# Mixture of experts: rows picked through tables in device memory instead of by matrix products

**Profile.** The page is one execution under the profiler, slowest core; times in us unless marked ns, Lnnn a source line. Parts: engine busy times, 40 slices in busy tenths (PEclk is TensorE's granted clock), DMA queues, the critical chain, the costliest instruction groups (busy, mean ns, idle before and its releaser), DMA issues.

```text
span 2219.0 us, 31081 instructions
## 1 busy us (share of the span) xinstructions
PE 2171.2 (98%) x12554; PEld 1908.7 (86%) x12554; DVE 1771.5 (80%) x2312; ACT 1376.4 (62%) x1785; POOL 30.3 (1%) x14
## 2 busy tenths in 40 slices
PE   7999999999999999999999999989999999999999
PEld 6989999888888888888888888879899998889997
DVE  4776657669899999999898999977777768768776
ACT  4554536558777787777777877747554445454443
POOL 0010002000000000000000000000000000000000
PEclk9999999989999999999999999998999999999999
DMA  8445654549999999999999999925346555226553
GB/s 281 143 134 190 205 176 138 178 163 390 348 365 381 347 365 349 366 351 357 354 353 361 360 366 346 370 86 160 119 145 205 182 181 165 94 96 209 182 182 117
DMA packets 280167, 546.65 MB, mean 246 GB/s; under 512 B 8524, under 2 KB 113616, under 8 KB 279888
## 3 DMA queue, kind: packets, MB, share of 16 engines
q1 hardware_dynamic: 276800, 535.33, 68.9%
q10 hardware_dynamic: 3040, 8.72, 1.1%
q0 software_dynamic: 176, 0.53, 0.1%
HBM read 543.49 MB, written 1.05 MB: 245 GB/s over the span
## 4 chain that ended last, share of the span: by engine, by line
PE 91%; DVE 5%; DMA 1%; ACT 1%; issue 1%; SPq 0%; DVEq 0%; ACTq 0%
PE psum L416 19%; PE psum L418 19%; PE psum L417 19%; PE psum L410 9%; PE psum L411 8%; PE psum L412 8%; PE psum L1756 1%; DVE wl L399 1%; PE psum L1780 1%; DMA raw<-in_w_in 1%; PE psum L1769 1%; PE psum L879 0%; PE psum L2566 0%; PE psum L670 0%; PE psum L2499 0%
## 5 line engine op out<-in xcount | busy, mean ns | idle before, releaser
L399 DVE TENSOR_TENSOR wl<-raw,wh 128x1024 fp32r<-128x1024 f32 x640 | 769.6, 1230 | 176.9 <-ACT wh L391 172.1
L391 ACT ACTIVATE wh<-raw 128x1024 fp32r<-128x1024 f32 x640 | 660.2, 1050 | 279.2 <-PE psum L412 130.9
L399 DVE TENSOR_TENSOR wl<-arena,wh 128x1024 fp32r<-128x1024 f32 x384 | 457.9, 1221 | 32.8 <-ACT wh L391 24.3
L410 PE MATMUL psum<-xh,wh 128*128 128x256 f32 x1600 | 460.2, 288 | 4.0 <-DVE wl L399 1.7
L391 ACT ACTIVATE wh<-arena 128x1024 fp32r<-128x1024 f32 x384 | 404.6, 1062 | 93.7 <-PE psum L418 93.7
L411 PE MATMUL psum<-xl,wh 128*128 128x256 f32 x1600 | 456.0, 285 | 0.0
L412 PE MATMUL psum<-xh,wl 128*128 128x256 f32 x1600 | 455.8, 285 | 0.0
L416 PE MATMUL psum<-wh,xh 128*128 128x512 f32 (+1 forms) x1136 | 447.9, 394 | 0.6 <-DVE wl L399 0.2
L418 PE MATMUL psum<-wh,xl 128*128 128x512 f32 (+1 forms) x1136 | 441.9, 389 | 0.0
L417 PE MATMUL psum<-wl,xh 128*128 128x512 f32 (+1 forms) x1136 | 441.1, 388 | 0.0
L410 PEld LDWEIGHTS psum<-xh,wh 128*128 128x128 f32 x1600 | 310.5, 194 | 11.0 <-DVE wl L399 2.5
(11 more groups left out here) (388 smaller groups left out, 1671.0 us busy)
## 6 DMA issues: line engine op xcount, KB each, us to landing
arena<-in_moe_g SPq DMA_DIRECT2D x72, 1024.0 KB, 7.2
arena<-in_moe_u SPq DMA_DIRECT2D x72, 1024.0 KB, 7.6
raw<-in_moe_d SPq DMA_DIRECT2D x64, 1024.0 KB, 7.4
arena<-in_moe_d SPq DMA_DIRECT2D x48, 1024.0 KB, 7.0
raw<-in_ff_up SPq DMA_DIRECT2D x48, 1024.0 KB, 5.1
raw<-in_moe_g SPq DMA_DIRECT2D x40, 1024.0 KB, 7.5
raw<-in_moe_u SPq DMA_DIRECT2D x40, 1024.0 KB, 7.2
raw<-in_ff_down SPq DMA_DIRECT2D x24, 1024.0 KB, 4.9
```

What stands on the lines that cost most here:

```text
L391: A.activation(unit(s, i)[0], raw_half(s, i), ACT.Copy).then_inc(*s.w_hi.tick(i))
L399: V.tensor_tensor(lo, raw_half(s, i), hi.bitcast(F), SUB).then_inc(*s.w_lo.tick(i))
L410: T.matmul(ps, wh, x[0][:, k, :], start=k == 0, stop=False)
```

**Starting point.**

- time, median of 3 runs: 2213.02 us (2211.51 to 2218.23)
- the profiled execution's own time: 2220.78 us
- its span: 2219.0 us
- TensorE busy: 98% of the span
- VectorE busy: 80%
- ScalarE busy: 62%
- GpSimd busy: 1%
- granted TensorE clock, mean: 0.986
- read from device memory: 543.49 MB
- written to it: 1.05 MB

**Task.**

```python
def moe_swiglu(x, router, wg, wu, wd):
    xf = x.reshape(b * s, d)                      # 256 x 1024
    logits = (xf @ router).astype(jnp.float32)    # 256 x 8
    top_v, top_i = lax.top_k(logits, TOP_K)       # TOP_K = 2
    gates = jax.nn.softmax(top_v, axis=-1)
    dense_g = jnp.sum(jax.nn.one_hot(top_i, N_EXPERTS, dtype=jnp.float32) * gates[..., None], axis=1)
    y = jnp.zeros_like(xf)
    for e in range(N_EXPERTS):
        y = y + dense_g[:, e:e + 1] * swiglu(xf, wg[e], wu[e], wd[e])   # wg, wu 1024 x 3584, wd 3584 x 1024
    return y.reshape(b, s, d)

x = layer_norm(DN_ALPHA * x + f, ln2_g[l], ln2_b[l])   # f = moe_swiglu(...)
```

**Change tried.** Two tables are made in device memory: `token_rows`, with 128 rows for each expert and a spare part, and `expert_rows`, with 128 result rows for each of the first seven experts. During the dense feed-forward stage GpSimd copies input rows to the parts of experts 1 to 7 in seven transfers, each behind a piece of that stage, so that no row is read unwritten. During expert 0 VectorE works out where each token's row goes (`dve_places`), and GpSimd sends the rows of X there in four indirect transfers. The rows of experts 1 to 7 are then loaded from the table and turned by transposes. Expert 0 is still gathered by products.

Experts 0 to 6 don't multiply by the gate in `hidden`. ScalarE copies their results out of PSUM in f32, GpSimd stores them, and during expert 7 four indirect transfers fetch each token's two result rows, which VectorE multiplies by the gates and adds. Expert 7 is scattered by products as before. The second pass (`more`) stays with products. The last transposes of an expert, `turn(e, 6)`, move from behind `down(e, 5)` to the middle of it.

```diff
+    XD = nc.dram_tensor("token_rows", (1536, 1024), F, kind="Internal").ap()
+    YD = nc.dram_tensor("expert_rows", (896, 1024), F, kind="Internal").ap()
+    PIX, GEFF = SC[:, 1016:1017], SC[:, 908:912]
+    XS, YS, G0 = flat(XT[:, 0:4, :]), flat(XT[:, 4:8, :]), ar(4608, 1024)
+    BACK = [G0, XS, YS, G0]
+    def dve_places():
...
+        V.tensor_copy(IDX[:, 0:4], to).then_inc(*dve.tick())
+        V.tensor_copy(IDX[:, 4:8], back).then_inc(*dve.tick("mo.idx"))
+
+    def pool_rows():
+        for e in range(1, 8):
+            G.wait_ge(*dve.of(f"f0.hl{e}"))
+            G.dma_start(XD[128 * e:128 * e + 128, :], d["x"][128 * (e % 2):128 * (e % 2) + 128, :]).then_inc(*filled.tick("all"))
+
+    def pool_experts():
+        G.wait_ge(*filled.of("all"))
+        G.wait_ge(*dve.of("mo.idx"))
+        for n in range(4):
+            G.indirect_dma_start(out=XD, out_offset=bass.IndirectOffsetOnAxis(ap=IDX[:, n:n + 1], axis=0),
+                                 in_=X[:, n % 2, :], in_offset=None).then_inc(*sent.tick("all"))
+        G.wait_ge(*sent.of("all"))
+        for e in range(1, 8):
+            if e > 1:
+                G.wait_ge(*pe.of(f"xe{e - 1}.1"))
+            G.dma_start(XS, XD[128 * e:128 * e + 128, :]).then_inc(*rows_in.tick(e))
+            G.wait_ge(*act.of(f"y{e - 1}.1"))
+            G.dma_start(YD[128 * e - 128:128 * e, :], YS).then_inc(*rows_out.tick(e - 1))
+        G.wait_ge(*rows_out.of(6))
+        for n in range(4):
...
+            G.indirect_dma_start(out=BACK[n], out_offset=None, in_=YD,
+                                 in_offset=bass.IndirectOffsetOnAxis(ap=IDX[:, 4 + n:5 + n], axis=0)
+                                 ).then_inc(*back_in[n].tick(n))
+    def by_matrix(s, e):
+        return s is more or e == 7
...
+            if s is main and e:
+                T.wait_ge(*rows_in.of(e))
+                for k in range(4):
+                    i = T.transpose(to[:, k * CAP:(k + 1) * CAP], XS[:, (4 * b + k) * P:(4 * b + k + 1) * P], ident)
+            else:
...
-                if e > 0 and j in (1, 2):
+                if e > 0 and j in (1, 2) and by_matrix(s, e - 1):
                     scatter(e - 1, 2 * j - 2)
...
-                if j == 4 and e < 7:
+                if j == 4 and e < 7 and by_matrix(s, e + 1):
                     prepare(e + 1)
             if e < 7:
                 gather(e + 1, 0)
-            down(e, 5)
+            down(e, 5, (0,))
             turn(e, 6)
+            down(e, 5, (1,))
             if e < 7:
                 gather(e + 1, 1)
             down(e, 6)
...
+            if not by_matrix(s, e):
+                V.tensor_tensor(HT[(e + j) % 2], TH[(e + j) % 2], GU[(e + j) % 2][1], MUL).then_inc(*s.dve.tick(f"h{e}.{j}"))
+                return
...
+        def returned(n):
+            t = n % 2
+            V.wait_ge(*back_in[n].of(n))
...
+            V.scalar_tensor_tensor(ACC[:, t, :], BACK[n], GEFF[:, n:n + 1], ACC[:, t, :], MUL, ADD).then_inc(*dve.tick(f"back{n}"))
```

More of the change, by code:

```diff
@@ L273, in program @@
     FL = sb("flag", [P, 8], I32)
+    IDX = sb("idx", [P, 8], I32)
+    XD = nc.dram_tensor("token_rows", (1536, 1024), F, kind="Internal").ap()
+    YD = nc.dram_tensor("expert_rows", (896, 1024), F, kind="Internal").ap()
     PSM = ctx.enter_context(nc.psum_tensor("psum", [P, 8, 512], F))
@@ L285, in program @@
     b_v_in = sig("bv_landed", 16)
+    filled, sent, rows_in, rows_out = (sig(f"{x}_landed", 16) for x in ("fill", "sent", "rows_in", "rows_out"))
+    back_in = [sig(f"back{n}_landed", 16) for n in range(4)]
     res_in, ln_in, tz_in, out_done = sig("x_landed", 16), sig("ln_landed", 16), sig("tz_landed", 16), sig("out_landed", 16)
@@ L1590, in dve_params @@
         V.tensor_scalar(NSP, NSP, -4.0, None, MUL).then_inc(*dve.tick())
+        V.tensor_tensor(GTT, ident, C("iota")[:, 0:128], MUL).then_inc(*dve.tick())
+        V.wait_ge(*dve.last())
+        V.tensor_reduce(PIX, GTT, AX, ADD).then_inc(*dve.tick("par.pix"))
         V.tensor_scalar(HBA, S("rba"), 0.5, None, MUL).then_inc(*dve.tick())
@@ L1724, in dve_gates, with each @@
         V.tensor_copy(FL[:, 1:2], RSM[:, 9:10]).then_inc(*dve.tick("mo.flag"))
+    def dve_places():
+        def each(x):
+            return x.rearrange("p (r t e) -> p r t e", r=2, t=2)
+        kept, at, both, row = EQ[:, 0:16], EQ[:, 16:32], EQ[:, 32:64], EQ[:, 64:96]
+        back, in7, to, in8, spare = (EQ[:, 96 + 4 * n:100 + 4 * n] for n in range(5))
+        te = "p (t e) -> p t e"
+        V.tensor_scalar(kept, RPOS, float(CAP), None, ALU.is_lt).then_inc(*dve.tick())
+        V.scalar_tensor_tensor(at.rearrange(te, t=2), C("iota")[:, 0:8].unsqueeze(1).to_broadcast([P, 2, 8]), 128.0,
+                               RPOS.rearrange(te, t=2), MUL, ADD).then_inc(*dve.tick())
+        V.tensor_scalar(spare, C("iota")[:, 0:4], 128.0, 1024.0, MUL, ADD).then_inc(*dve.tick())
+        V.wait_ge(*dve.last())
+        for r in range(2):
+            V.scalar_tensor_tensor(both[:, 16 * r:16 * r + 16], RRANK, float(r), kept, ALU.is_equal, MUL).then_inc(*dve.tick())
+        V.tensor_scalar(spare, spare, PIX, None, ADD).then_inc(*dve.tick())
+        V.wait_ge(*dve.last())
+        for r in range(2):
+            V.tensor_tensor(row[:, 16 * r:16 * r + 16], both[:, 16 * r:16 * r + 16], at, MUL).then_inc(*dve.tick())
+        V.wait_ge(*dve.last())
+        yield
+        rt = "p (r t) -> p r t"
+        for x, y, n in ((back, row, 7), (in7, both, 7), (to, row, 8), (in8, both, 8)):
+            V.tensor_reduce(x.rearrange(rt, r=2), each(y)[:, :, :, 0:n], AX, ADD).then_inc(*dve.tick())
+        V.wait_ge(*dve.last())
+        V.tensor_tensor(in8, in8, spare, MUL).then_inc(*dve.tick())
+        V.tensor_tensor(to, to, spare, ADD).then_inc(*dve.tick())
+        V.tensor_tensor(GEFF, in7, RSM[:, 4:8], MUL).then_inc(*dve.tick("mo.geff"))
+        V.wait_ge(*dve.last())
+        V.tensor_tensor(to, to, in8, SUB).then_inc(*dve.tick())
+        V.wait_ge(*dve.last())
+        V.tensor_copy(IDX[:, 0:4], to).then_inc(*dve.tick())
+        V.tensor_copy(IDX[:, 4:8], back).then_inc(*dve.tick("mo.idx"))
@@ new lines, in pool_rows @@
+    def pool_rows():
[17 more added lines that the diff above has]
+        for n in range(4):
+            if n == 1:
+                G.wait_ge(*pe.of("xe7.1"))
+            if n == 3:
+                G.wait_ge(*dve.of("back0"))
+            G.indirect_dma_start(out=BACK[n], out_offset=None, in_=YD,
+                                 in_offset=bass.IndirectOffsetOnAxis(ap=IDX[:, 4 + n:5 + n], axis=0)
+                                 ).then_inc(*back_in[n].tick(n))
@@ L1740, in prepare @@
         def prepare(e):
+            T.wait_ge(*dve.of("mo.gate"))
             T.wait_ge(*s.dve.of(f"sel{e}"))
@@ L1753, in gather @@
                 take_mb()
[L1754 to L1757, removed]
+            if s is main and e:
[3 more added lines that the diff above has]
+            else:
+                for k in range(4):
+                    for t in range(2):
+                        i = T.matmul(to[:, k * CAP:(k + 1) * CAP], X[:, t, (4 * b + k) * P:(4 * b + k + 1) * P], SE[:, t, :],
+                                     start=t == 0, stop=t == 1)
             i.then_inc(*s.pe.tick(f"xe{e}.{b}"))
@@ L1794, in product, with down @@
                     i.then_inc(*s.pe.tick(("unit", u), f"{'gu'[m]}{e}.{j}"))
-        def down(e, j):
+        def down(e, j, ns=range(2)):
             T.wait_ge(*s.dve.of(f"hl{e}.{j}"))
             if j == 0 and e > 0:
-                T.wait_ge(*s.dve.of(f"y{e - 1}.1"))
-            for n in range(2):
+                T.wait_ge(*(s.dve if by_matrix(s, e - 1) else s.act).of(f"y{e - 1}.1"))
+            for n in ns:
                 for c, u in enumerate(s.w.un[f"d{e}.{j}.{n}"]):
@@ L1820, in pe_experts @@
                 product(e, j, 0)
-                if (e, j) == (0, 0):
-                    T.wait_ge(*dve.of("mo.gate"))
+                if (e, j) == (0, 0) and by_matrix(s, 0):
                     prepare(0)
@@ L1886, in act_experts @@
                 gathered(e + 1, 0)
+            hi_to(s, s.w.un[f"d{e}.5.0"][1] + NU, end)
+            turned(e, 6)
             hi_to(s, s.w.un[f"d{e}.5.1"][1] + NU, end)
-            turned(e, 6)
             if e < 7:
@@ L1892, in act_experts @@
             A.wait_ge(*s.pe.of(f"down{e}.6"))
+            if not by_matrix(s, e) and e > 0:
+                A.wait_ge(*rows_out.of(e - 1))
             for h in range(2):
-                A.activation(YE[0][:, h * 512:(h + 1) * 512], YB[h], ACT.Copy).then_inc(*s.act.tick(f"y{e}.{h}"))
+                y = YE[0] if by_matrix(s, e) else YS
+                A.activation(y[:, h * 512:(h + 1) * 512], YB[h], ACT.Copy).then_inc(*s.act.tick(f"y{e}.{h}"))
     def dve_experts(s, o):
@@ L1899, in select @@
         def select(e):
-            if e > 0:
+            if s is main and e:
+                V.wait_ge(*pe.of("xe0.1"))
+            elif e > 0:
                 V.wait_ge(*s.pe.of(f"xe{e - 1}.1"))
```

(29 more changed lines are left out.)

**Estimate beforehand.** The prediction took TensorE to bound the expert stage: 18.9 us of gather, 13.2 of scatters and 4 of preparations sum to 36 us saved, with a few us lost to late weights. Forecast 2181 us, between 2172 and 2200 with 8 chances in 10.

**Outcome.** New time over old: 0.9827, so faster.

| | before | after |
|---|---|---|
| time, median | 2214.59 us (2211.51 to 2218.23, 4 runs) | 2176.77 us (2173.03 to 2180.58, 4 runs) |
| ratio | | 0.9827, 95% interval 0.9809 to 0.9844 |
| span of the profiled execution | 2219.0 us | 2172.2 us |
| granted TensorE clock, mean | 0.986 | 0.991 |
| read / written | 543.49 / 1.05 MB | 552.93 / 10.49 MB |

The kernel is 37.8 us faster. The two profiled executions differ by 46.8 us; 7.2 us of that lie behind the experts, in stages that the change doesn't touch (744.0 and 736.8 us from the stage's end to the end of the span, with a granted clock of 0.90 and 0.93 over their first 100 us). Within the expert stage, from TensorE's first gather record to the first record of the next stage, the traces show 999.8 us before (475.20 to 1474.99) and 960.6 us after (474.78 to 1435.43): 39.2 us.

What follows compares the result with a forecast made beforehand.

Steps and rivals of the forecast that it cites:

- late weights: Expert stage: the memory rate was expected to hold, with a few us lost to weights that come late.
- TensorE set the pace with no waits: Expert stage: TensorE always busy in both 120 us stretches, longest waits 4.6 and 1.4 us; what leaves its queue leaves the time.
- sum of 36 us: Expert stage: time leaving TensorE's queue through shorter gathers, dropped scatters and dropped preparations, 36 us together.
- gather (18.9): Row picking for seven experts: eight transposes, 0.88 us, replace products of 3.58 us, saving 18.9 us.
- scatters (13.2): Putting results back: four scatters of 0.47 us each go for seven experts, saving 13.2 us.
- preparations (4): Seven preparations go, each two transposes and four narrow records, about 0.6 us each, saving 4 us.
- narrow records: Four short TensorE records in each preparation, estimated at 0.08 to 0.1 us each.
- moved turn would keep the shorter gather from opening a wait: Last turn inside the down product: six products of 0.23 us a piece and more before its use, so no wait.
- some 381 GB/s: Expert stage memory traffic: 44 MB in about 118 us plus 1 MB of rows, expected to hold.
- strongest rival: Expert stage: transfers already limited at 358 GB/s, so 11.5 MB of rows add 32 us, 2245 us; slower overall given 0.08.

**Why the prediction was right.**

The main cause: the expert stage is bound by TensorE's list, and the change takes 5.2 us of short records out of it for each expert. The step from one expert to the next fell from 123.7 to 118.5 us, and the kernel from 2214.6 to 2176.8 us. Two steps of the prediction missed by little and in one direction: it left out a wait that the moved turn removes, and it allowed a few us for late weights that TensorE hardly felt.

- That TensorE set the pace with no waits, so that what leaves its list leaves the time, held. After the change it was busy for 120.00 of every 120 us, too, and its waits for VectorE's weight parts came to 0.3 us in the stage. With the gather alone moved to the table (VectorE's additions and subtractions all kept), the kernel took 2193.8 us; with the return alone, 2193.9 us; and before, 2216.0 us in the same runs. Both keep the moved turn. Each part gave what it took out of TensorE's list: steps of 121.0 and 121.2 us. The Trainium skill (PSUM — Partial Sum Buffer, "Engine vs sequencer instructions") says that matmuls start and complete in program order. The trace agrees: the gather's 1.79 us stood between down products that had all that they needed, and shortening it moved all that followed.
- The sum of 36 us by gather (18.9), scatters (13.2) and preparations (4) was close to the measured 37.8, whose interval goes from 34.5 to 42.3 us. For one step the prediction's terms give 5.2 us and the traces show 5.2. The narrow records, an estimate of 0.08 to 0.1 us each, took 0.34 us for four.
- What the sum left out: before, TensorE waited 1.4 us in the last expert for the low part of the last turned rows, as there is no next gather to fill the gap. Moving the turn removed that wait, and with it 0.3 us, as the product behind such a wait took 0.50 us and not 0.23. With these 1.7 us the sum is 37.7 us. Moved alone, the turn gave 2214.3 us against 2216.0 in the same runs, a difference inside the noise.
- That the moved turn would keep the shorter gather from opening a wait held. With the whole change and the turn put back, TensorE waited 8.2 us in eight places, the step was 119.7 us instead of 118.5, and the kernel took 2186.6 us. The copy (0.61 us) and the subtraction (0.70 us) between a turn and its use no longer fit behind a half gather of 0.44 us, while they did behind one of 1.79.
- The memory rate was called some 381 GB/s. From 860 us on 380 to 382 were measured, but in the 240 us from 500 us on it was 393 to 395, where the kernel before had 365 to 370. A few us were to be lost to late weights, from 2177 up to the predicted 2181. Weights did come late, but only between 500 and 620 us: ScalarE waited for loads eight times, 5.3 us in all, and TensorE's waits for weight parts were 0.3 us in the whole stage, so nothing to speak of was lost. Loads took 8.2 to 9.9 us to land instead of 7.2 to 7.6 (gate and up weights), and the ring of buffers took that up.
- The strongest rival, transfers already at their limit at 358 GB/s and 2245 us, is refuted by the change itself: the DMA engines brought 380 to 395 GB/s, and the step became shorter. The limit lies higher. With nine loads of each expert's rows instead of one, the engines brought 396 GB/s, the step stretched to 125.2 us, and the kernel took 2231.0 us. The Trainium skill (DMA: Bandwidth & Descriptors, "Bandwidth") gives 425 GB/s for 16 MB into one core with the pair's other core idle, and about 358 for each when both stream. No run here shows 425, but 396 on one core lies well above 358, so the second figure is no bound for this kernel.

The two profiled executions differ by more than the medians, 46.8 us of span against 37.8. In them 7.2 us lie behind the experts, beside a granted clock of 0.90 against 0.93 just behind the stage, and 1.0 us in the first gather, at 0.68 against 0.93. The change touches neither place; what moved the clock wasn't tried.

**What to carry to other kernels.**

Where one engine's list runs without gaps, the records that only move data (picking rows, putting them back, turning the matrix that does it) are worth their step on the chain, and transfers can take their place as long as another engine's time covers their latency and the memory rate still has room. Work out that rate before the change: here 44 MB of weights and 1 MB of rows in 118.5 us need 381 GB/s, and by an estimate a step shorter than about 114 us (45.1 MB at the 396 GB/s at which this kernel's transfers stopped) would have turned TensorE's bound into one of transfers. When a filler between a result and its use gets shorter, move the producer ahead in the same change; here that was worth 9.8 us, and nothing that the times show without the shorter filler.

**What the runs showed of the hardware.**

The DMA share of the profile is no measure of what is left. It read 1.00 at 358 GB/s, 1.03 at 382, and 1.04 both at 395 in the whole change, where no load came late between 620 and 740 us, and at 396 with nine loads of the rows, where ScalarE waited for loads throughout. The time from issue to landing said more: medians of 7.2 to 7.6 us for 1 MB of gate or up weights before, 8.2 to 9.9 us after, and 15 to 17 us at the limit.

At the limit the loads of one queue were slowed and those of the other were not. With nine loads in a row, those of 0.5 MB, each issued after the one before had landed, took a median of 7.1 us, no longer than the 9.4 us with one load. The 1 MB weight loads beside them went from between 8.2 and 9.9 us to between 15 and 17. So the added rows took their rate from the weights: an expert's 44 MB in a step of 125.2 us instead of 118.5 are 352 GB/s instead of 372. Whether the size of the loads, their number in flight or the queue decides that wasn't tried.
